# Moving the first twenty weight copies, the state-store waits and the last down projection of a hybrid decoder layer

**Trace summary.** One profiled execution on the slowest core, in us unless ns is written; L12 is line 12 of the kernel. 1 busy time (PEld: TensorE's weight loads), 2 busy tenths in 40 slices (PEclk: granted clock), 3 DMA queues, 4 the chain that ended last, 5 costly groups with the idle time before them and its releaser, 6 DMA issues.

```text
span 1300.9 us, 21414 instructions; the slowest of 8 cores (1288.5 to 1300.9 us)
## 1 busy us (share of the span) xinstructions
PE 1031.6 (79%) x6486; PEld 565.4 (43%) x6486; DVE 671.9 (52%) x1318; ACT 522.7 (40%) x1099; POOL 236.4 (18%) x201
## 2 busy tenths in 40 slices
PE   2868764470634948999999999999999989789993
PEld 1445433340412414444444544444544448368841
DVE  4892379960333334565455556455555445334443
ACT  4877732260535414443063644044654133222102
POOL 0587473200125010122010112010021101000000
PEclk9899886795756988999999999999999999889997
DMA  8433535997964996498487343766243348134412
GB/s 239 144 98 113 101 66 85 153 126 107 219 107 92 192 185 180 103 171 219 134 251 200 122 128 120 190 220 201 102 131 116 127 162 245 49 129 134 153 57 67
DMA packets 56590, 186.67 MB, mean 143 GB/s; under 512 B 12160, under 2 KB 18464, under 8 KB 55296
## 3 DMA queue, kind: packets, MB, share of 16 engines
q1 hardware_dynamic: 42944, 128.86, 32.9%
q0 software_dynamic: 13536, 56.43, 25.0%
HBM read 204.85 MB, written 37.03 MB: 186 GB/s over the span
## 4 chain that ended last, share of the span: by engine, by line
PE 47%; DMA 8%; DVE 7%; issue 5%; ACT 4%; POOL 3%; DVEq 0%; ACTq 0%; POOLq 0%; SPq 0%
PE ps L2148 14%; PE ps L2168 12%; PE ps L2109 10%; PE ps L2126 4%; DMA arena<-wcast 4%; DMA wcast<-wst 3%; PE vv L1992 2%; DVE arena L1573 2%; POOL arena L1438 2%; ACT arena L1852 2%; DVE arena L1584 1%; DMA vws<-arena 1%; ACT arena L1941 1%; PE vv L2011 1%; PE ps L1982 1%
## 5 line engine op out<-in xcount | busy, mean ns | idle before, releaser
L2148 PE MATMUL ps<-arena 128*128 128x512 bf16 (+1 forms) x1760 | 316.5, 340 | 0.7 <-ACT arena L1902 0.7
L2148 PEld LDWEIGHTS ps<-arena 128*128 128x128 bf16 x1760 | 171.1, 99 | 131.7 <-issue 4.6
L2168 PE MATMUL ps<-arena 128*128 128x512 bf16 (+1 forms) x748 | 163.2, 379 | 0.0
L2109 PE MATMUL ps<-arena 128*128 128x512 bf16 (+1 forms) x800 | 150.5, 345 | 13.3 <-ACT arena L1871 6.7
L1927 ACT ACTIVATE arena<-ps 128x512 f32<-128x512 f32 (+1 forms) x110 | 56.7, 515 | 168.8 <-PE ps L2148 165.7
L1716 DVE SCALAR_TENSOR_TENSOR arena<-ps,arena 128x512 f32<-128x512 f32 (+1 forms) x102 | 70.4, 691 | 90.7 <-PE ps L2168 90.5
L2109 PEld LDWEIGHTS ps<-arena 128*128 128x128 bf16 x800 | 79.2, 100 | 79.0 <-issue 19.8
L2168 PEld LDWEIGHTS ps<-arena 128*128 128x128 bf16 (+1 forms) x748 | 71.9, 97 | 90.4 <-issue 4.7
L1438 POOL TENSOR_TENSOR arena<-arena 128x1024 bf16<-128x1024 f32 x32 | 60.4, 1895 | 273.8 <-DVE arena L1586 273.8
L1688 DVE SCALAR_TENSOR_TENSOR arena<-arena,ps 128x512 f32<-128x512 f32 (+1 forms) x110 | 64.2, 584 | 85.0 <-ACT arena L1927 82.9
L1692 DVE TENSOR_TENSOR arena<-ps,arena 128x512 bf16<-128x512 f32 (+1 forms) x110 | 64.7, 588 | 63.0 <-PE ps L2148 55.0
(11 more groups left out here) (247 smaller groups left out, 1465.6 us busy)
## 6 DMA issues: line engine op xcount, KB each, us to landing
arena<-wcast SPq DMA_DIRECT2D x192, 512.0 KB, 4.7
wcast<-wst POOLq DMA_DIRECT2D x48, 512.0 KB, 16.1
arena<-xo POOLq DMA_DIRECT2D x32, 512.0 KB, 10.5
y<-arena POOLq DMA_DIRECT2D x16, 512.0 KB, 4.7
arena<-xp SPq DMA_DIRECT2D x14, 512.0 KB, 4.9
arena<-xo SPq DMA_DIRECT2D x13, 512.0 KB, 4.2
arena<-w_u SPq DMA_DIRECT2D x1, 2048.0 KB, 12.5
arena<-kd SPq DMA_DIRECT2D x8, 256.0 KB, 11.8
```

Of the source, the lines that this page charges most:

```text
L2109: ins = e.matmul(ps[:, 0:n], lhsT=w[:, kc, dc], rhs=x[:, kc, c0:c0 + n], start=(kc == 0), stop=(kc == nk - 1))
L2148: ins = e.matmul(ps[:, 0:n], lhsT=w[:, kc, ff * 128:(ff + 1) * 128], rhs=h2T[:, kc, lc:lc + n], start=(kc == 0), stop=(kc == 7))
L2168: ins = e.matmul(ps[0:rows, :], lhsT=hT[:, fgp * 8 + kc, j * 128:j * 128 + rows], rhs=wd[kc // 4][:, kc % 4, :], start=(kc == 0), stop=(kc ...
```

**Timings so far.**

| what | value |
|---|---|
| time, median of 3 runs (range) | 1301.83 us (1300.93 to 1304.98) |
| profiled execution, its own time | 1302.52 us |
| its span on the slowest core (all cores) | 1300.9 us (1288.5 to 1300.9) |
| busy share: TensorE, VectorE, ScalarE, GpSimd | 79%, 52%, 40%, 18% |
| chain that ended last: TensorE, DMA, VectorE | 47%, 8%, 7% |
| DMA engines busy, tenths, slices of 32.5 us, 0 to 16 | 8 4 3 3 5 3 5 9 9 7 9 6 4 9 9 6 4 |
| main block's first instructions | about 324 us |
| GpSimd's copies: number, median from issue to landing | 48, 16.1 us |
| TensorE waits for weight loads in the first M and O | 6.6 and 18.3 us |

**Computes.**

```python
h = rms_norm(x, norm1_g)
q, k, v, u, gates = split(h @ w_in)               # gates += b_gate
attn_out = sliding_window_attention(rope(q), rope(k), v, sinks)
h_t = lb * h_{t-1} + bb @ u_t                     # complex, 32 groups of 64 states
ssm_out = z * sigmoid(z @ w_glu + b_glu), z = gelu(Re(C h) + d * u)
merged = sigmoid(g_a) * (attn_out @ w_branch_attn) + sigmoid(g_s) * (ssm_out @ w_branch_ssm)
x = x + merged @ w_out
h2 = rms_norm(x, norm2_g)
x = x + (silu(h2 @ w_ffn_gate) * (h2 @ w_ffn_up)) @ w_ffn_down
y = rms_norm(x, norm_f_g)                         # d_model 1024, d_ff 2816
```

**Patch.** GpSimd issues copies 0 to 11 in fours after the B parts 1 to 3, and 12 to 19 in pairs after the four C parts; the copies 8 to 19 that it issued in the tail of the first block are gone there. In main it issues 20 to 23 at once and 24 to 27 after the second attention block, both unpaced, and 28 to 39 in paced pairs after the first x loads. The waits for the state stores go from the end of the first block's SyncE program to the start of main's. The sample's key and value rows are stored by SyncE, not by GpSimd, after the first eight weight loads, and two constant loads follow there. The very last half of the down projection goes row block by row block over all 22 pieces of d_ff in one accumulation, and the final normalisation of a row block follows the sum of the next.

```diff
@@ -423,8 +423,6 @@
             e.dma_start(out=sres_o, in_=hnr).then_inc(S["smp_out"], 16)
             e.wait_ge(S["smp"], mark.hni)
             e.dma_start(out=sims_o, in_=hni).then_inc(S["smp_out"], 16)
-            e.wait_ge(S["h_out"], 32)
-            e.wait_ge(S["smp_out"], 32)
 
         mark.cq = {q: 6 * q + 6 for q in range(4)}
         mark.bq = {q: 6 * q + 6 for q in range(4)}
@@ -1177,9 +1175,11 @@
                     e.wait_ge(S["wkv_s"], 8)
                     e.memset(US, 0.0).then_inc(S["us0"], 1)
                 b_part(q)
+                for n in range(4):
+                    cast(e, 4 * q - 4 + n)
             for q in range(4):
                 c_part(q)
-                cast(e, 2 * q); cast(e, 2 * q + 1)
+                cast(e, 2 * q + 12); cast(e, 2 * q + 13)
             ps_full(e, ("u", SMP))
             e.dma_start(out=wglu_t, in_=w_glu).then_inc(S["wglu_in"], 16)
             e.wait_ge(S["u"], u_no(SMP) + 1)
@@ -1195,9 +1195,6 @@
             for j in range(4):
                 e.dma_start(out=xs_f[j], in_=xo[j * 128:j * 128 + 128, :].rearrange("(c s) d -> s c d", s=16)).then_inc(S["xa_in%d" % j], 16)
             e.dma_start(out=wqk, in_=w_qkv).then_inc(S["wqk_in"], 16)
-            for n in range(8, 16):
-                cast(e, n)
-            paced_casts(e, 16); paced_casts(e, 18)
 
         with nc.Block() as block:
             block.vector(ssm_dve)
@@ -1401,17 +1398,26 @@
                             plan_s(4 * ti + 4 + b)
                     dense(("pu", ti, ft, cg))
             for hf in range(2):
-                for fgp in range(3):
+                if (ti, hf) == (3, 1):
                     for (g0, rows, j) in tsubs(ti):
-                        dense(("d", ti, hf, fgp, j))
+                        dense(("d", ti, hf, 2, j))
+                else:
+                    for fgp in range(3):
+                        for (g0, rows, j) in tsubs(ti):
+                            dense(("d", ti, hf, fgp, j))
 
         mk = {}
 
         def main_sp(e):
-            for dst, src in ((g2t, g2b), (gft, gfb)):
-                e.dma_start(out=dst, in_=src).then_inc(S["const2_in"], 16)
-
+            e.wait_ge(S["h_out"], 32)
+            e.wait_ge(S["smp_out"], 32)
             for n, key in enumerate(wkeys):
+                if n == 8:
+                    e.wait_ge(S["kwin_f"], mk["kwin_smp"])
+                    e.dma_start(out=kws_o[:, 127, :], in_=kvf2[0][0:NS, 0:128]).then_inc(S["smp_kv"], 16)
+                    e.dma_start(out=vws_o[:, 127, :], in_=kvf2[0][0:NS, 128:256]).then_inc(S["smp_kv"], 16)
+                    for dst, src in ((g2t, g2b), (gft, gfb)):
+                        e.dma_start(out=dst, in_=src).then_inc(S["const2_in"], 16)
                 if n < 50:
                     e.wait_ge(S["cast%d" % (n // 4)], 64 if n < 48 else 32)
                 if n >= 8:
@@ -1447,11 +1453,8 @@
             e.dma_start(out=VSb[0:112, :, :], in_=vwin[:, 1:113, :].rearrange("b j e -> j b e")).then_inc(S["smp_ld"], 16)
             e.dma_start(out=KSb[112:127, :, :], in_=kwin[:, 113:128, :].rearrange("b j e -> j b e")).then_inc(S["smp_ld"], 16)
             e.dma_start(out=VSb[112:127, :, :], in_=vwin[:, 113:128, :].rearrange("b j e -> j b e")).then_inc(S["smp_ld"], 16)
-            paced_casts(e, 20); paced_casts(e, 22)
-            paced_casts(e, 24); paced_casts(e, 26)
-            e.wait_ge(S["kwin_f"], mk["kwin_smp"])
-            e.dma_start(out=kws_o[:, 127, :], in_=kvf2[0][0:NS, 0:128]).then_inc(S["smp_kv"], 16)
-            e.dma_start(out=vws_o[:, 127, :], in_=kvf2[0][0:NS, 128:256]).then_inc(S["smp_kv"], 16)
+            for n in range(20, 24):
+                cast(e, n)
             for j in range(4):
                 row_norm(j, 0)
                 row_norm(j, 1)
@@ -1459,8 +1462,9 @@
                     e.wait_ge(S["smp_kv"], 32)
                     e.dma_start(out=KSb[127:128, :, :], in_=kws_o[:, 127:128, :].rearrange("b j e -> j b e")).then_inc(S["smp_ld"], 16)
                     e.dma_start(out=VSb[127:128, :, :], in_=vws_o[:, 127:128, :].rearrange("b j e -> j b e")).then_inc(S["smp_ld"], 16)
-                elif j < 3:
-                    paced_casts(e, 26 + 2 * j)
+                if j == 1:
+                    for n in range(24, 28):
+                        cast(e, n)
 
             def residual(ti, j):
                 e.dma_start(out=x1[0:NS if j == 4 else 128, j, :], in_=xrow(TOK if j == 4 else ti * 512 + j * 128)).then_inc(S["x1_in%d" % j], 16)
@@ -1469,7 +1473,8 @@
                 residual(0, j)
             for key in first_attn(1):
                 x_load(key)
-            paced_casts(e, 32); paced_casts(e, 34); paced_casts(e, 36); paced_casts(e, 38)
+            for n in range(28, 40, 2):
+                paced_casts(e, n)
             for ti in range(4):
                 if ti < 2:
                     for key in first_attn(ti + 2):
@@ -1706,15 +1711,19 @@
 
             def Dn(ti):
                 for hf in range(2):
-                    for fgp in range(3):
+                    for fgp in (range(3) if (ti, hf) != (3, 1) else [2]):
                         for (g0, rows, j) in tsubs(ti):
                             ps = ps_full(e, ("d", ti, hf, fgp, j))
                             e.wait_ge(S["xn2"], mk["T2", ti, j])
-                            if fgp:
+                            if fgp and (ti, hf) != (3, 1):
                                 e.wait_ge(S["down"], mk["down", ti, hf, fgp - 1, j])
                             xv = x1[0:rows, j, hf * 512:(hf + 1) * 512]
                             mk["down", ti, hf, fgp, j] = did(e.scalar_tensor_tensor(out=xv, in0=ps[0:rows, :], scalar=0.5, in1=xv, op0=ALU.mult, op1=ALU.add), "down")
                             freed["d", ti, hf, fgp, j] = ("down", count["down"])
+                            if (ti, hf) == (3, 1) and j:
+                                y_row(3, j - 1)
+                if ti == 3:
+                    y_row(3, 4)
 
             def y_row(ti, j):
                 rows = NS if j == 4 else 128
@@ -1757,8 +1766,6 @@
                 O(ti)
                 F(ti)
                 Dn(ti)
-            for (g0, rows, j) in tsubs(3):
-                y_row(3, j)
 
         def squares_done(e):
 
@@ -2155,8 +2162,20 @@
                                 if r == 1 and b < 4:
                                     scores(4 * ti + 4 + b)
 
+            def last_down(e, ti):
+                for (g0, rows, j) in tsubs(ti):
+                    key = ("d", ti, 1, 2, j)
+                    ps = ps_open(e, key)
+                    for fc in range(NFT):
+                        wd = w_ready(e, ("fd", ti, 1, fc // 4)).rearrange("p (k c) -> p k c", c=512)
+                        ins = e.matmul(ps[0:rows, :], lhsT=hT[:, fc, j * 128:j * 128 + rows], rhs=wd[:, fc % 4, :], start=(fc == 0), stop=(fc == NFT - 1))
+                    ins.then_inc(ps_sem(key), 1)
+
             def Dn(ti):
                 for hf in range(2):
+                    if (ti, hf) == (3, 1):
+                        last_down(e, ti)
+                        continue
                     for fgp in range(3):
                         nk = 8 if fgp < 2 else 6
                         wd = [w_ready(e, ("fd", ti, hf, 2 * fgp + i)).rearrange("p (k c) -> p k c", c=512) for i in range(2)]
@@ -2210,7 +2229,7 @@
                 for kh in range(2):
                     wfree["o", ti, hf, kh] = bank_count(("o", ti, sl, hf))
                 for g in range(6):
-                    wfree["fd", ti, hf, g] = bank_count(("d", ti, hf, g // 2, sl))
+                    wfree["fd", ti, hf, g] = bank_count(("d", ti, hf, 2 if (ti, hf) == (3, 1) else g // 2, sl))
             for fg in range(11):
                 wfree["fg", ti, fg] = bank_count(("pg", ti, fg * 2 + 1, cl))
                 wfree["fu", ti, fg] = bank_count(("pu", ti, fg * 2 + 1, cl))
```

**Outcome.** Faster: a run takes 1.2% less time than it did.

| | before | after |
|---|---|---|
| time, median | 1302.82 us | 1288.97 us |
| ratio, 95% interval | | 0.9881 (0.9847 to 0.9915) |
| span of the profiled execution, slowest core (all cores) | 1300.9 us (1288.5 to 1300.9) | 1287.2 us (1254.6 to 1287.2) |

The change made the kernel faster by 1.2%, less than a third of what was forecast: 1288.97 us lies above the range of 1240 to 1278 us, and a gain under 2% ("same") had been given a chance of 0.02. Disturbed runs, in which one or both dies ran at a lower clock, are left out of every ratio here.

The account below looks back on a forecast made before the run. The prediction took the shared DMA engines, and orders making compute engines wait for them, as the bound. Gains of 35 + 12 + 4 + 3 less 3 and 6 gave 45 us, hence 1257 us, range 1240 to 1278.

Parts of the forecast that it names:

- the charge of 6 us for these copies: Beside the x steps: twelve extra copies cost 6 us, since DMA is three to five tenths busy and x loads run five ahead.
- The strongest way to be slower: In the x steps: bursts of four copies starve them, 84 us lost against 54 won, about 1332 us; slower had chance 0.03.
- The seam, 35 us: Between the two blocks: VectorE idles 37.18 us for late copies and state stores; taking both out gains about 35 us.
- The attention, 12 us: First attention: without copy waits and with SyncE storing the sample rows, block 1 is normalised near 378, not 389.8: about 12 us.
- The first projections, 3 us lost: First gate and output projections: late weight loads remain, as many copies and loads meet there, four copies move in; 3 us lost.
- The end, 4 + 3 us: End of the kernel: final rows done by row block gain 4 us, earlier stores about 3 us.
- the store half of the seam: Between the two blocks: state stores queued behind the copies come back even later than these; part of the 35 us.

**Why the prediction was wrong.**

**The main cause.** The kernel won only 13.7 us in span because twelve more weight copies, moved beside the x steps, kept the loads of x waiting and made that stage 44.6 us longer on the slowest core (206.3 to 250.9 us), against 58.3 us won in all the rest. (A copy is a DMA of GpSimd's that converts a piece of weights in DRAM from f32 to bf16; the x steps are the first block's loop over blocks of 128 x rows, read through five buffers.) ScalarE, which takes each x row block first, waited 53.1 us for x loads instead of 3.1. With the first block's copies put back where they were and the rest of the change kept, the stage took 207.2 us (the kernel 1281.8 us, since the gain at the end of the first block went with them). With the same twelve copies issued one by one and from one B part earlier on, it took 219.6 us and the kernel ran at 0.9686 of the time before instead of 0.9881.

**The step that failed** is the charge of 6 us for these copies, from two readings: that the DMA engines were three to five tenths busy there, and that x loads run five ahead. What was charged with 6 us measured 44.6 us. The busy share is an average over 32.5 us, and copies were issued four at a time, eight within 22 us. Eight copies (4.19 MB written) took nine tenths of all DMA engines for 40 us, 36 us or 4.5 us each. Five buffered x rows last at most about 5 x 4.8 = 24 us, and a load in the trace before was issued only 8 to 11 us before its rows were needed. So a queue of 36 us of copies outlasts the buffers, whatever the mean share. Nor does an x load get half the bandwidth meanwhile, which would double its 4 us: a copy's packet held an engine for 4.5 us, an x row's packet for 0.21, and an x load has eight of them on each engine. Taking turns with copies it would need up to about 36 us, and x loads landed after 16.5 to 36.6 us in that stretch, 26.8 at the median, instead of 4.1. The Trainium skill, page "DMA: Bandwidth & Descriptors", section "Queues, rings and completion order", says that each DMA engine goes round its queues packet by packet. The trace agrees as far as it goes: the x load issued at 79.75 us landed 26.8 us later, far beyond what a half share of the engines would give, but it did land, at 106.5 us, while the copies still filled the engines. Whether the page's packets are those that the profile counts is not shown, and no run changed the packets alone; that these turns delay the loads is argued from the times.

**The strongest way to be slower** was named rightly, x steps starved by bursts of copies, but given too little chance (0.03) and priced too high: twelve copies at 7 us gave 84 us, while twelve at the measured 4.5 us are 54 us, and the stage lost 44.6.

**The seam, 35 us: right in size, wrong in half its cause.** The seam is the time from the first block's last work to main's first. With the tail ahead of it, it fell from 118.3 to 81.4 us, by 36.9 us; VectorE now goes from one block to the next in 0.36 us instead of 37.18. The prediction said that the last copies of the tail and, behind them, the state stores held it. The stores did not. In the trace of the kernel before, the last of them was issued at 260.8 us and landed 44.4 us later, at 305.2, a moment after the third batch of copies was issued (304.22), while main started at 324; SyncE, which waits for these stores, then sat another 18.8 us for the other engines:

```profile
260.80 19.99 SPq L425 DMA_DIRECT2D sims<-arena  x1
```

```profile
sims<-arena SPq DMA_DIRECT2D x1, 128.0 KB, 44.4
```

```profile
SPq L1202 <- PEq L1202: 18.8, 1, 18.8
```

With the waits for the stores taken out of the block, but the copies back in its tail, main still started at 322.9 us and tail and seam took 115.7 us. So all but 2.6 us of the gain is that of the copies leaving the tail. The forecast came out because the change removed both.

**The attention, 12 us:** 9.9 measured. GpSimd no longer waits ahead of the rows' normalisation, and the sample rows no longer hold it: block 1 was normalised 13.1 us after block 0 (371.85 and 384.96 us), 13.5 forecast, instead of 17.0.

**The first projections, 3 us lost:** not lost. TensorE's waits for weight loads there were 24.9 us before and 20.6 after, and the whole stretch from the residual loads to TensorE's end shortened by 5.5 us. The cause of the other 1.2 us stays open.

**The end, 4 + 3 us:** from TensorE's last product to the last store's issue 8.8 us became 4.8, the 4 us forecast; from that issue to the end 12.0 became 10.0, 2 us instead of 3.

Without the charge for the copies the terms sum to 51 us, and 58 to 62 us were gained outside the x steps in the change and in the three kernels that differ from it only in how copies 0 to 11 are issued (medians of 1258.7, 1266.5 and 1269.2 us). The terms were not all right: the first projections were 8.5 us better than forecast, and the store half of the seam was worth at most 2.6 us. But only one was off by enough to leave the range, the copies' charge, by 39 us.

**What to carry to other kernels.**

Before moving transfers into a stage with "free" DMA time, compare the time of what will be queued at once (here 8 x 4.5 us) with the time by which the stage's own loads run ahead of their use (here 8 to 11 us, though five buffers and 4.8 us a step suggest 24); the mean DMA share does not show it. Here background copies cost least when they were issued one at a time and spread over more of the stretch: 13.3 us on the slowest core instead of 44.6. Small urgent loads should be kept out of their queue: a 4 KB load behind sixteen copies took 67.1 us, and TensorE waited 53.2 us for it. One term can lose a sum whose others nearly hold, so the doubtful term deserves the width of the range, not a small charge.

**What the hardware showed that was not expected.**

- A DMA that converts f32 to bf16 from DRAM to DRAM held an engine 4.5 us for each packet of 32 KB written, twenty times the 0.21 us of a plain load's packet of 4 KB; 0.5 MB written cost 4.5 us of all 16 engines, against 1.7 us for an x load of 0.5 MB (34.4% of 50 us for 5.28 MB, about ten such loads). Most of this is bytes: a copy reads 1.05 MB of f32 and writes 0.52 MB, so it moves 1.57 MB to and from DRAM, 350 GB/s in 4.5 us, and the x load reads 0.52 MB, about 306 GB/s (estimates from these times and the tiles' sizes). Whether the engines or the DRAM behind them set the 4.5 us was not tried.
- The cores drifted apart: the x steps ended within 201.8 to 206.3 us over the eight cores before, and within 221.7 to 250.9 after, with the same copies on each. It is not a fixed core that is late: core 1 took 1281.2 us in one execution after and 1249.5 in another. Why one core's copies and loads go faster than another's was not tried.
- Issuing can stall too: SyncE's issue of the last state store took 19.99 us before and 19.70 with the first block's copies put back where they were, while the tail's copies filled the DMA engines, and 1.94 us after.
